# Forgetting attention by pairs of heads on halves of TensorE's array, laid between the key, value and output projections

**Trace summary.** How to read it: one execution, slowest core, us unless ns; L and a number is a source line. 1 busy time by engine, 2 the same in 40 slices (tenths; PEclk the granted TensorE clock), 3 DMA queues, 4 the chain that set the end, 5 groups by cost and what they waited for, 6 DMA issues and landing times. The chain is left out here.

```text
span 2309.1 us, 24144 instructions
## 1 busy us (share of the span) xinstructions
PE 2169.5 (94%) x9884; PEld 1732.1 (75%) x9884; DVE 1020.2 (44%) x1449; ACT 700.1 (30%) x943; POOL 352.2 (15%) x279
## 2 busy tenths in 40 slices
PE   4999999999989999999999998998888999999998
PEld 4887788888767945577888887886555678888877
DVE  5656644544543245554232235334566342223243
ACT  2222322122233234423222232434333232222242
POOL 2203411001312000024000013001111111001120
PEclk8999799999989968899999997998788999999999
DMA  8654354654312200022323321321000322232230
GB/s 306 212 187 148 138 188 161 240 183 155 119 56 73 92 0 1 1 73 77 97 82 111 95 69 46 112 77 47 1 1 1 110 82 92 82 119 91 73 110 37
DMA packets 178718, 227.70 MB, mean 99 GB/s; under 512 B 5109, under 2 KB 162543, under 8 KB 178607
## 3 DMA queue, kind: packets, MB, share of 16 engines
q1 hardware_dynamic: 177008, 225.33, 29.5%
q10 hardware_dynamic: 1598, 0.82, 0.1%
HBM read 224.04 MB, written 2.10 MB: 98 GB/s over the span
## 5 line engine op out<-in xcount | busy, mean ns | idle before, releaser
L518 PE MATMUL bank<-operand_hi,w_hi 128*128 128x512 f32 x1704 | 674.3, 396 | 13.2 <-issue 7.8
L521 PE MATMUL bank<-operand_hi,w_lo 128*128 128x512 f32 x1704 | 671.9, 394 | 7.1 <-DVE w_lo L1461 7.1
L524 PE MATMUL bank<-operand_lo,w_hi 128*128 128x512 f32 x1704 | 671.9, 394 | 2.7 <-DVE operand_lo L1532 2.3
L1461 DVE TENSOR_TENSOR w_lo<-w_raw,w_hi 128x2048 fp32r<-128x2048 f32 (+2 forms) x170 | 368.7, 2170 | 616.3 <-ACT w_hi L1010 608.1
L518 PEld LDWEIGHTS bank<-operand_hi,w_hi 128*128 128x128 f32 x1704 | 325.3, 191 | 83.6 <-issue 14.4
L521 PEld LDWEIGHTS bank<-operand_hi,w_lo 128*128 128x128 f32 x1704 | 324.9, 191 | 77.6 <-DVE w_lo L1461 10.0
L1010 ACT ACTIVATE w_hi<-w_raw 128x2048 fp32r<-128x2048 f32 (+2 forms) x170 | 297.5, 1751 | 279.6 <-PE bank L524 166.7
L524 PEld LDWEIGHTS bank<-operand_lo,w_hi 128*128 128x128 f32 x1704 | 324.5, 190 | 75.4 <-DVE operand_lo L1532 5.5
L2129 POOL TENSOR_TENSOR hidden_lo<-scratch,hidden_hi 128x512 fp32r<-128x512 f32 x80 | 102.2, 1299 | 1017.7 <-DVE scratch L1619 809.0
L521 PE MATMUL bank<-hidden_hi,w_lo 128*128 128x512 f32 x624 | 243.2, 390 | 3.1 <-DVE w_lo L1461 3.1
L518 PE MATMUL bank<-hidden_hi,w_hi 128*128 128x512 f32 x624 | 244.8, 392 | 1.0 <-ACT w_hi L1010 1.0
(11 more groups left out here) (323 smaller groups left out, 2199.5 us busy)
## 6 DMA issues: line engine op xcount, KB each, us to landing
mod_raw<-in_w_ada_dram SPq DMA_DIRECT2D x42, 1024.0 KB, 5.5
w_raw<-in_ffn_w_gate_dram SPq DMA_DIRECT2D x22, 1024.0 KB, 5.4
w_raw<-in_ffn_w_up_dram SPq DMA_DIRECT2D x22, 1024.0 KB, 5.4
w_raw<-in_conv_w_in_dram SPq DMA_DIRECT2D x12, 1024.0 KB, 5.2
w_raw<-in_ffn_w_down_dram SPq DMA_DIRECT2D x16, 768.0 KB, 4.4
w_raw<-in_w_in_dram SPq DMA_DIRECT2D x12, 1024.0 KB, 5.3
w_raw<-in_w_gate_dram SPq DMA_DIRECT2D x11, 1024.0 KB, 5.3
w_raw<-in_w_up_dram SPq DMA_DIRECT2D x11, 1024.0 KB, 5.3
```

What stands on the lines that cost most here:

```text
L518: e.matmul(bank, wh[:, k, c], hi[k], start=first, stop=False)
L521: e.matmul(bank, wl[:, k, c], hi[k], start=False, stop=False)
L524: ins = e.matmul(bank, wh[:, k, c], lo[k], start=False, stop=stop and last)
L1461: e.tensor_tensor(w_lo[i % 2][:, 0:n], w_raw[i % 3][:, 0:n], w_hi[i % 2][:, 0:n].bitcast(F32), ALU.subtract).then_inc(*mark(lo_cut, "lo", i))
```

**Starting point.**

| | before |
|---|---|
| median of three runs | 2314.71 us (2311.36 to 2318.05) |
| profiled execution, its own time | 2310.91 us |
| span of the profile | 2309.1 us |
| TensorE busy (matmuls) | 2169.5 us, 94% |
| VectorE, ScalarE, GpSimd busy | 1020.2, 700.1, 352.2 us |
| mean granted TensorE clock | 0.934 of full speed |

**Computes.**

```python
k = (h @ w_k).reshape(bsz, s, N_HEADS, HEAD_DIM).transpose(0, 2, 1, 3)
v = (h @ w_v).reshape(bsz, s, N_HEADS, HEAD_DIM).transpose(0, 2, 1, 3)
log_f = jax.nn.log_sigmoid((h @ w_f + b_f).astype(jnp.float32))
log_fcum = jnp.cumsum(log_f, axis=1).transpose(0, 2, 1)
...
for i in range(s // Q_BLOCK):          # blocks of 128 queries
    logits = jnp.einsum("bhqd,bhkd->bhqk", qb, kb, preferred_element_type=jnp.float32)
    logits = logits + log_fcum[:, :, q0:kend, None] - log_fcum[:, :, None, :kend]
    logits = jnp.where(kpos[None, :] <= qpos[:, None], logits, -jnp.inf)
    p = jax.nn.softmax(logits, axis=-1)
    outs.append(jnp.einsum("bhqk,bhkd->bhqd", p.astype(vb.dtype), vb))
o = jnp.concatenate(outs, axis=2).transpose(0, 2, 1, 3).reshape(bsz, s, d)
return o @ w_o
```

**Patch.** Heads are worked in eight pairs. The scores of the two heads are issued in turn, one on rows 0 to 63 of the array and one on rows 64 to 127, into two banks; the mask is added the same way, in two halves of 64 rows for each head. The values of the two heads are issued in turn into partitions 0 to 63 and 64 to 127 of one bank. The query blocks of a pair go in three steps: block 3, blocks 2 and 0, block 1. The forget sums are stored to DRAM once and broadcast to 128 partitions by DMA, two transfers of 256 KB for a pair, in place of the two matmuls, the selector on VectorE and the copy on ScalarE. Key and value projections alternate; after the first of each, their matmuls are cut into units (3 matmuls of 512 columns, or 6 of 256), as are the first two pieces of the output projection, and these 128 units are laid between the steps of attention. Masks and identity for the pairs are loaded and rounded to fp32r, and the output projection reads its input from other tiles. VectorE works with the negated score, so that a negation of each maximum is left out.

The diff, cut to its core:

```diff
--- before.py
+++ after.py
...
-        put_full("fox_k", t["w_k"], span(0, D))
-        put_full("fox_v", t["w_v"], span(0, D))
+        for c0 in span(0, D):
+            put_full("fox_k", t["w_k"], [c0])
+            put_full("fox_v", t["w_v"], [c0])
...
-        Q, K, V = G[0:8], G[8:16], G[16:24]
-        v_nat = view(g_home, 16, TT, D)
-        fox_probs = lambda h: E[0:4] if h % 2 == 0 else E[4:8]
-        fox_probt = lambda h: E[12:16] if h % 2 == 0 else E[16:20]
-        fox_fb = lambda h: E[8 + h % 2]
-        score_bank = lambda n: (B[0], B[1], B[4])[n % 3]
-        fox_turn_bank = (B[2], B[3], B[5], B[2])
+        Q, K = G[0:8], G[12:20]
+        FOX_PAIRS = FOX_HEADS // 2
+        v_nat = [g_home[:, n * S:n * S + D] for n in (8, 10, 20, 22)]
+        O_hi, O_lo = G_hi[0:8], G_lo[0:8]
+        fox_probs = lambda hh, i: E[4 * hh + i][:, 0:(i + 1) * P]
+        fox_fb = lambda p, hh: E[8 + 2 * (p % 2) + hh]
+        fox_probt = lambda hh: E[12 + 4 * hh:16 + 4 * hh]
+        probt_view = lambda hh: view(e_home, 12 + 4 * hh, TT, S)
+        minus_f, pair_raw = E[20], E[0]
+        score_bank, turn_bank = B[2:4], B[4:6]
+        value_bank = lambda p: B[6 + p % 2]
...
+        FOX_TILES = ((3,), (2, 0), (1,))
...
+        lin_units = []
+        for i in [i for j in range(1, DT // 2) for i in (where["fox_k"][j], where["fox_v"][j])]:
+            if plan[i][0] == "fox_k":
+                lin_units += [("lin", i, b, (k,)) for b in range(2) for k in range(DT)]
+            else:
+                lin_units += [("lin", i, ti, (k, k + 1)) for ti in range(TT) for k in range(0, DT, 2)]
+        for i in where["fox_o"][0:2]:
+            lin_units += [("lin", i, b, (k,)) for k in range(DT - 1) for b in range(2)]
+        lin_units += [("lin", i, b, (DT - 1,)) for i in where["fox_o"][0:2] for b in range(2)]
+        FOX, units = [], iter(lin_units)
+
+        def lin(n):
+            FOX.extend(u for _, u in zip(range(n), units))
+
+        for p in range(FOX_PAIRS):
+            FOX.append(("scores", p, 0))
+            lin(2)
+            if p:
+                FOX.append(("turn", p - 1, 2))
+                lin(2)
+                FOX.append(("values", p - 1))
+                lin(2)
+            else:
+                lin(4)
+            FOX.append(("scores", p, 1))
+            lin(2)
+            FOX.append(("turn", p, 0))
+            lin(2)
+            FOX.append(("scores", p, 2))
+            lin(3)
+            FOX.append(("turn", p, 1))
+            lin(1)
+        lin(5)
+        FOX.append(("turn", FOX_PAIRS - 1, 2))
+        lin(4)
+        FOX.append(("values", FOX_PAIRS - 1))
+        lin(len(lin_units))
...
+            def load_forget(p):
+
+                for s in due(seen, ("forget_stored",), ("fox_max", p - 2, 2) if p >= 2 else ("mods", len(SEGS) - 1)):
+                    e.wait_ge(*s)
+                for hh in range(2):
+                    e.dma_start(fox_fb(p, hh), forget_sums[2 * p + hh:2 * p + hh + 1, :].to_broadcast((P, S))).then_inc(
+                        *mark(forget_landed[p % 2], "forget", p))
...
+                if i == where["fox_v"][0]:
+                    for s in due(seen, ("f_scan",)):
+                        e.wait_ge(*s)
+                    e.dma_start(forget_sums, minus_f[R, :]).then_inc(*mark(forget_stored, "forget_stored"))
+                    load_forget(0)
+                    load_forget(1)
+                elif where["fox_k"][1] < i <= where["fox_o"][0]:
+                    n = i - where["fox_k"][1]
+                    for p in {2: (2,), 3: (3, 4)}.get(n, (n + 1,) if n >= 4 else ()):
+                        load_forget(p)
...
-            for i in where["fox_k"]:
-                take(i)
-                product(i, H_hi, H_lo, h_kv, l_kv)
-            for i in where["fox_v"]:
-                take(i)
-                product_tokens(i, h_kv, l_kv)
-
-            score_n = [0]
-
-            def fox_forget(h):
-                for s in due(seen, ("fcum",), ("select", h), ("forget_moved", h - 1) if h else ("mods", len(SEGS) - 1)):
-                    e.wait_ge(*s)
-                e.matmul(B[7][:, :], sel[R, :], fcum_hi[R, :], start=True, stop=False)
-                e.matmul(B[7][:, :], sel[R, :], fcum_lo[R, :], start=False, stop=True).then_inc(*mark(sums_full, "forget", h))
-
-            def fox_scores(h):
-                r = slice(FOX_DIM * (h % 2), FOX_DIM * (h % 2) + FOX_DIM)
-                for i in range(TT):
-                    n, b = (i + 1) * P, score_n[0]
-                    bank = score_bank(b)
-                    for s in due(seen, ("emptied", place_of[where["fox_v"][-1]] + 3), ("k_moved", 7), ("normed", 1, DT - 1),
-                                 ("score_used", b - 3) if b >= 3 else None):
-                        e.wait_ge(*s)
-                    e.matmul(bank[:, 0:n], Q[h // 2][r, i * P:(i + 1) * P], K[h // 2][r, 0:n], start=True, stop=False)
-                    for s in due(seen, ("masks",)):
-                        e.wait_ge(*s)
-                    e.matmul(bank[:, i * P:n], ident_r[:, :], mask_r[:, :], start=False, stop=True).then_inc(
-                        *mark(scores_full, "score", h, i))
-                    score_n[0] += 1
-
-            def fox_turn(h):
-                pr = fox_probs(h)
+            take(where["fox_k"][0])
+            product(where["fox_k"][0], H_hi, H_lo, h_kv, l_kv)
+            take(where["fox_v"][0])
+            product_tokens(where["fox_v"][0], h_kv, l_kv)
...
+            def fox_scores(p, x):
+
+                start = 0
+                for i in FOX_TILES[x]:
+                    n = (i + 1) * P
+                    for hh in range(2):
+                        r = slice(FOX_DIM * hh, FOX_DIM * hh + FOX_DIM)
+                        for s in due(seen, ("q_moved", p), ("k_moved", p), ("fox_max", p, x - 1) if x else ("fox_max", p - 1, 2) if p else bank_free(2 + hh)):
+                            e.wait_ge(*s)
+                        e.matmul(score_bank[hh][:, start:start + n], Q[p][r, i * P:(i + 1) * P], K[p][r, 0:n], start=start == 0, stop=False,
+                                 skip_group_check=True)
+                    start += n
+                start = 0
+                for i in FOX_TILES[x]:
+                    n = (i + 1) * P
+                    for half in range(2):
+                        for hh in range(2):
+                            r = slice(FOX_DIM * hh, FOX_DIM * hh + FOX_DIM)
+                            for s in due(seen, ("pair_masks",)):
+                                e.wait_ge(*s)
+                            ins = e.matmul(score_bank[hh][:, start + i * P:start + n], pair_r[r, half * P:(half + 1) * P],
+                                           pair_r[r, (2 + half) * P:(3 + half) * P], start=False, stop=half == 1, skip_group_check=True)
+                    start += n
+                ins.then_inc(*mark(scores_full, "score", p, x))
+
+            def fox_turn(p, x):
+
+                last = (p, x - 1) if x else (p - 1, 2)
+                before = [("fox_pt", *last, hh) for hh in range(2)] if p or x else [("normed", 1, DT - 1)]
+                for hh in range(2):
+                    bank, c = (turn_bank[0], 2 * P * hh) if x == 2 else (turn_bank[hh], 0)
+                    for i in FOX_TILES[x]:
+                        for j in range(i + 1):
+                            for s in due(seen, ("prob", p, hh, i), *before):
+                                e.wait_ge(*s)
+                            ins = e.transpose(bank[:, c:c + P], fox_probs(hh, i)[:, j * P:(j + 1) * P], ident)
+                            c += P
+                    ins.then_inc(*mark(turned_full, "fox_turned", p, x, hh))
+
+            def fox_values(p):
+
                 for j in range(TT):
-                    bank = fox_turn_bank[j]
-                    for i in range(j, TT):
-                        for s in due(seen, ("prob", h, i), ("fox_pt", h - 1 if j < 3 else h, (3, 1, 2, 0)[j]) if h or j == 3 else None):
-                            e.wait_ge(*s)
-                        ins = e.transpose(bank[:, i * P:(i + 1) * P], pr[i][:, j * P:(j + 1) * P], ident)
-                    ins.then_inc(*mark(turned_full, "fox_turned", h, j))
-
-            def fox_values(h):
-                for j in range(TT):
-                    for s in due(seen, ("fox_pt", h, j), ("fox_o_lo", h - 1) if h else ("fz",)):
-                        e.wait_ge(*s)
-                    ins = e.matmul(B[6][:, j * P:S], v_nat[:, j, h // 2 * P:(h // 2 + 1) * P], fox_probt(h)[j][:, j * P:S],
-                                   start=j == 0, stop=j == TT - 1, skip_group_check=True)
-                ins.then_inc(*mark(values_full, "fox_value", h))
-
-            for h in range(2):
-                fox_forget(h)
-            fox_scores(0)
-            for h in range(FOX_HEADS):
-                fox_turn(h)
-                if h + 1 < FOX_HEADS:
-                    fox_scores(h + 1)
-                if h + 2 < FOX_HEADS:
```

(220 more changed lines are left out.)

130 lines of the change are left out of this document (27 added, 103 removed).

**Effect.** New time over old: 0.9559, so faster.

The changed kernel takes 2212.19 us (2210.34 to 2215.31) against 2314.38 us: ratio 0.9559, 95% interval 0.9541 to 0.9577, or 102 us less. Its profiled execution took 2215.31 us, its span 2213.5 us, at a mean granted clock of 0.946.

A forecast was written before the change was run, and what follows sets the result against it. TensorE was taken to bound the attention stage: eight pairs at 10.3 us make 83 us instead of 178, a gain of 95 us, of which 12 are given back, giving 2232 us, range 2207 to 2263.

The forecast's parts named there:

- TensorE bounds the stage: Attention stage: TensorE is the limit, full in steady attention at clock 0.84, at 0.58 with a quarter idle over two heads.
- halves overlap as in the recurrence: Scores, masks, values: two heads on opposite halves run together, as recurrence records passed in about 1.1 us instead of 2.3, 2.2.
- The work of a pair, put at 10.3 us: Attention, two heads: scores 2.9 us, masks 2.1, turns 2.4, values 2.9 at full clock, 10.3 instead of 20.6.
- The attention stage before, put at 178 us: Attention in the old kernel: sixteen heads make 165 us and the slow start about 13 more.
- the units hold the clock at 1.00: Projection units laid between attention steps fill the waits and should keep the granted clock at 1.00, as in projections alone.
- 12 us given back to waits: Mixed stretch: 12 of the 95 us gain lost to chains between steps and the first forget broadcast.
- The slower way: Mix of fp32 halves and projections gets half clock; 168 us of attention and units become 336, about 2388 us; chance 0.03.

**Why the prediction was right.**

**The cause.** The kernel went from 2314.4 to 2212.2 us, 102 us, for three reasons that were measured apart. Halves of the array: with scores, masks and values issued one head after the other (masks over all rows), and the rest of the change kept, the kernel took 2247.6 us, so halves are worth 35 us there; in a stage of its own they are worth 47 us (2298.7 against 2251.8). Steps laid between the projections: with attention as a stage of its own and halves kept the kernel took 2251.8 us, so this is worth 40 us, and 51 us with serial heads (2298.7 against 2247.6). The rest, forget sums by DMA, the work by pairs and the negated maximum, is the 15 us between 2314.4 and 2298.7. Of these, two matmuls of the forget sums' size for each head, put back into the changed kernel, delayed the mark by 9.9 us (the mark is the first matmul of the layer norm behind the output projection, in the profiled execution); the other 5 were not tested apart. Halves and interleaving together are 87 of the 102 us, neither of them the larger by much. Each is worth some 11 us less when the other is there. This is explained only in part: in a stage of their own serial heads had up to 17 us more of half clock than halves and 13 us less of waits, between the projections up to 4 more and 3 less.

**That TensorE bounds the stage: right.** In the stretch where attention and projections are mixed, whatever was added to TensorE moved the time with it. Serial scores and masks added 3.47 us a pair in the timeline, 28 us, and 21 us to the time, while the turns' waits fell from 4.3 to 1.7 us; serial values added 12 us in the timeline and 14 to the time; matmuls of the forget sums' size added 9 us in the timeline and moved the mark by 9.9 us. It holds there alone: with halves in a stage of their own TensorE was busy for 86.1 of 115.4 us and waited for the other engines for most of the rest.

**That halves overlap as in the recurrence: right.** The prediction drew this from two stretches of alternating halves in another stage. Values of a pair took 2.31 us with column halves in turn and 3.86 us one head after the other at the same clock; scores and masks 3.50 and 6.97 (3.80 with scores on halves and masks over all rows). The Trainium skill, page "TensorE: Matmul & The Clock Gate", Part 3, says that matmuls on different row groups, and on different column groups, run at the same time; this trace agrees, for fp32 and two halves.

**The work of a pair, put at 10.3 us: the term that was mis-sized.** It measured 7.75 us. Scores and masks had been priced one by one from the kernel before, 2.9 and 2.1 us; together they took 3.5, and most of that miss is the masks'. The price of a mask, 0.26 us, was read where each stood behind its own score; two full masks in a row took 0.28. In a kernel with masks over all rows and scores on halves, the scores of a pair took 2.75 us and the masks 1.05; with half masks the two together took 3.50, so the doubled number of masks cost nothing. Turns took 1.94 us instead of 2.4, values 2.31 instead of 2.9. In eight pairs this is 21 us less work than forecast.

**The attention stage before, put at 178 us: right.** It measured 175.3 us, from the first forget matmul to the first matmul of the output projection.

**That the units hold the clock at 1.00: right, and larger than the text made it.** The forecast priced a pair at full clock without saying how much of the gain that was. A granted clock of 0.80 over 175.3 us, between the levels 2.4 and 1.2 GHz, is 70 us at the lower. It costs 35 us if TensorE works all that time, and 29 at least, as it waited for 11 us of the stage; after, 0.99 over 162.7 us costs 1.6 us. So 28 to 33 of the 102 us are clock. This is not a fourth cause beside the three above: it is a part of what they are worth. The Trainium skill, page "TensorE: Matmul & The Clock Gate", Part 1, says that the clock is gated to half when TensorE idles and released by activity. The dip of the changed kernel at 826 us, behind a wait of 2.5 us, agrees. The stage before shows more than that: there the clock also fell with TensorE recorded busy. Windows of the kernel before, over the values of one head (length, busy us and instructions of TensorE, its weight loads, VectorE, ScalarE and GpSimd, granted clock, DMA share, GB/s):

```profile
885.00:887.00 2.00, 2.00 (x7) 0.70 (x5) 0.98 (x6) 1.05 (x3) 0.00 (x0) 1.00 0.00 0
887.00:888.00 1.00, 1.00 (x4) 0.64 (x4) 0.85 (x3) 0.27 (x3) 0.00 (x0) 0.85 0.00 0
888.00:889.00 1.00, 1.00 (x2) 0.41 (x2) 0.16 (x1) 1.00 (x3) 0.00 (x0) 0.50 0.00 0
```

The values ran at 0.50 from 888 to 891 us, and the longest wait in the head before them was 0.2 us. Ahead of them stood ten turns, 4 us of scores on 64 of 128 rows with their masks, and two forget matmuls on 16 rows. The forget matmuls are not needed for it: the kernel with serial heads in a stage has none and ran values at 0.50 too, though with waits of up to 1.9 us. Which of the others brings the clock down was not tested alone.

**12 us given back to waits: the sum right, by luck.** 76.1 us were added to the projections for 62 us of work, 14 us more. Only 4.3 us of it are waits, most of them one of 2.5 us that ended at 824.5 us, where VectorE was 2.3 us in a weight's low part and the division came behind it; the dip in the clock to 0.54 between 826 and 828 us came less than 2 us later and costs under 2 us. The rest, about 8 us, is a term that the forecast did not have: the changes between steps and units. The first matmul behind each of the 56 steps takes about 0.1 us more to the next start than later ones, as 0.22 us instead of 0.12 with 256 columns behind a mask (806.08 to 806.30, then 806.42), and about half of the steps start 0.1 us late behind a unit.

**2232 us, 2207 to 2263: measured 2212.2.** The gain was 102 us where 83 were forecast. The pairs' work makes 21 us more, and 3 us of the 102 lie behind the mark; 3 us less come from the stage before, which was shorter than put, and 2 from what was given back. The slower way, half clock over the whole mixed stretch, did not come: even with serial heads its clock was 0.97.

**What to carry to other kernels.**

Where heads use 64 of the array's rows or columns, issue two of them in turn on opposite halves, and price the step as a whole, masks included: two at a time cost 3.5 us here where one after the other cost 7.0. Allow for each change between such a step and other matmuls, 0.1 to 0.2 us here. If the chain between steps (maximum, exponential, division, turn) is longer than their matmuls, lay independent matmuls between them. Here this removed 24 us of waits and up to 16 us of half clock from a stage that already had halves. Read the granted clock beside the busy share before calling a stage full: the stage before was 94% busy and lost some 30 us to half clock.

**What was not expected of the hardware.**

- The granted clock fell to 0.50 for 3 us in most heads of the stage before while TensorE was recorded busy, with no wait longer than 0.3 us; the same values took 3.8 to 4.0 us then and 2.2 us in the last head, which ran at full clock.
- Half masks of 64 rows by 128 columns cost so little beside their neighbours that sixteen for a pair took no longer than eight full ones: scores and masks took 3.50 us a pair with them and 3.80 with full ones.
- A change between attention's steps and full-array matmuls has a price: the first 256-column matmul behind half masks took 0.22 us to the next start, behind full-row masks 0.17 to 0.18, and later ones 0.12.
